# Loading flags earlier, holding back two blocks and halving the last expert pair's blocks in a two-layer encoder kernel

## The chip, the cores and the metric

The kernel runs on one core of one Trainium2 chip. The metric is the device time of one execution in microseconds (us), lower is better. A run is compared by the median of several executions.

## What is computed

Two layers of an encoder on 256 tokens of width 2048, in float32. Each layer normalises its input, projects it with one wide matrix, runs three mixers side by side (an attention, a dilated attention, an mLSTM), projects their outputs back and adds them to the residual. Then a mixture of 16 experts in 4 groups follows, of which each token uses two of one group:

```python
for l in range(DEPTH):                       # DEPTH = 2
    xn = rms_norm(x, norm_mix[l])
    ... = jnp.split(xn @ w_in[l], split_at, axis=-1)
    x = x + jnp.concatenate([y_mla, y_dil, y_ml], axis=-1) @ w_out[l]
    x = x + hier_moe(rms_norm(x, norm_ffn[l]), ...)

def hier_moe(x, wg, bg, we, be, w_gate, w_up, w_down):
    ...                                      # comb: two weights for each token, 16 experts
    h = jax.nn.silu(x @ w_gate[e]) * (x @ w_up[e])       # 2048 -> 512, for each expert e
    h = h * comb[..., None]
    return jnp.einsum('bsef,efd->bsd', h, w_down)        # 512 -> 2048
```

All weights of all experts are read in each layer: 16 experts of 12 MB.

## The kernel before

Everything is written out by hand for each engine, with semaphores between them; the program has five instruction streams and no planner at run time.

**The expert stage.** The experts are handled in eight pairs (`i` from 0 to 7; the code's `NE // 2 - 1` is pair 7, the last). For each expert at most `CAP` = 64 tokens are gathered into the rows of one tile, so that a pair fills 128 rows, the two experts' products running side by side on the two halves of TensorE's columns. A pair reads twelve blocks of 2 MB, each 16 KB on each of 128 partitions. Their names give matrix, half, expert of the pair and pair: `g00_7` and `g01_7` are the first half of the gate matrices of the two experts of pair 7, `u00_7`, `u01_7` of the up matrices, then `g10_7`, `g11_7`, `u10_7`, `u11_7`, and `dn00_7`, `dn01_7`, `dn10_7`, `dn11_7` for the down projection. TensorE works them in the order g0, u0, g1, u1, then dn0 and dn1: `expert(n, i)` runs 32 products in 4 `quarters` on each of two blocks (64 matmuls), and the down projection 32 matmuls on each two blocks, into the banks `dy0` to `dy3`. In between lie the scatter of the pair before (`scatter(i - 1, ...)`) and transposes. After the last pair follows its own scatter, `scatter(7, ...)`, in which DVE adds each bank to `X` (L2088).

**Blocks and buffers.** The blocks go through nine buffers in turn: six slots of `ring` and spare room in `XN`, `PR` and `BIAS`. SyncE (SP) issues all the loads in one queue in the order of use: `load(name, l, src)` waits until the buffer's last reader is through (`empty`), then starts the transfer (L670, L671). TensorE waits for a block with `block_in(name)`. `g11_7` lies in `XN` and waits for the end of `dy1` of pair 6, `u11_7` in `ring` and waits for `dy3` of pair 6, `dn11_7` in `ring` and waits for the end of `u0` of pair 7. The first pair's successors come already in smaller pieces of 4 or 8 KB a partition (`load_piece`).

**The next layer's first blocks.** `c0`, `c1` and `c2` (1.5 MB each) hold the latent columns of the next layer's input matrix. `c0` comes in four transfers as soon as `u0_7` is through (L684), `c1` and `c2` after `u1_7` and `dy1_7`. Behind them in SP's queue stands a wait on the first bank of the last scatter, `sc0_7`; then `up`, `mu0`, `mu1` and so on.

**The sweep.** If an expert got more than 64 tokens, a slow path (`with pe.If(due > 0)`, two nested stretches of code with a loop over the 16 experts) does them again. With these inputs it isn't taken: each engine waits for the flags, loads two values from SBUF into registers and jumps over that code. On TensorE this stands between the last pair and the last scatter:

```python
wait_alone(pe, *after("flags", l))
runs, due = sweep_due(pe)          # two register loads from SBUF
with pe.If(due > 0):
    ...
```

The flags are computed once a layer, ahead of pair 0. SP, ACT and DVE have the same three steps at the end of their own part of the layer.

Of the kernel before, what the change touches and what calls it, by code (L numbers as in the profile page):

```python
# [53 lines left out]
NE = NG * EPG  # L54


CAP = 64
# [273 lines left out]
def plan_slots():  # L331
# [23 lines left out]
    for j, name in enumerate(EXPERT):  # L355
# [8 lines left out]
IN_PIECES = {"dn01_0": "g0", "dn10_0": "g0", "dn11_0": "u0", "g00_1": "u0",  # L364
             "g01_1": "g1", "u00_1": "g1", "u01_1": "u1", "g10_1": "u1"}

DIAGONAL = (((0, 0, 0), (S, 1, 1)), ((0, 0, 0), (S, 1, 1)))
ACROSS = ((P, 1, 0), (P, 0, 1))

# [24 lines left out]
def build(nc, a, consts, onehot, lncount, out):  # L394
    with ExitStack() as ctx:
# [135 lines left out]
        dve_steps, act_steps = sem("dve_steps"), sem("act_steps")  # L531
        par_in, small_in = sem("par_in"), sem("small_in")
        pieces_in = {name: sem(f"pieces_in_{name}") for name in IN_PIECES}
        x_out, x_back = sem("x_out"), sem("x_back")
        x_in, c0_in = [sem(f"x_in{q}") for q in range(4)], [sem(f"c0_in{q}") for q in range(3)]
        const_in, bias_in, bias_out, pos_in, rw_in, done = map(
# [124 lines left out]
        @block.sync  # L661
        def _(sp):
            sp.dma_start(par[:, :, :], a["params"]).then_inc(par_in, 16)
            def load_x(q):
                sp.dma_start(X[:, 4 * q:4 * q + 4, :], a["x_t"][:, 4 * q:4 * q + 4, :]).then_inc(x_in[q], 16)

            def load(name, l, src, width=SLOT):
                due = empty(name, l)
                if due:
                    sp.wait_ge(*due)  # L670
                sp.dma_start(slot(name)[:, 0:width], src).then_inc(slot_full[SLOTS.where(name)], 16)  # L671

            def load_gate(j, l):

                load(f"g0{j}_0", l, a["moe_w_gate"][l, j, 0])

            for l in range(DEPTH):
                due, part = empty("c0", l), KT // 4 * LAT[0][1]
                if due:
                    sp.wait_ge(*due)  # L680
                for q in range(4):
                    if l == 0:
                        load_x(q)
                    sp.dma_start(slot("c0")[:, q * part:(q + 1) * part], a["w_lat0"][l][:, q * part:(q + 1) * part]).then_inc(  # L684
                        c0_in[q] if q < 3 else slot_full[SLOTS.where("c0")], 16)
                for j in (1, 2):
                    load(f"c{j}", l, a["w_lat12"][l, j - 1], width=KT * LAT[j][1])

                if l:
                    sp.wait_ge(*ready(f"sc0_{NE // 2 - 1}", l - 1))  # L690
                load("up", l, a["w_up"][l], width=3 * W_D + 1024)
                for j in range(W_M // CH):
                    load(f"mu{j}", l, a["w_main"][l, 3 * W_D // CH + j])
                load("mw", l, a["w_mqk"][l], width=UC)
                for j in range(3 * W_D // CH):
                    load(f"m{j}", l, a["w_main"][l, j])
                for j in range(3 * W_D // CH, N_SEQ):
                    load(f"m{j}", l, a["w_main"][l, W_M // CH + j])
                for j in range(N_OUT):
                    if j == 5:  # L700
                        sp.wait_ge(*copied(f"do{H_D // 2 - 1}", l))
                        sp.dma_start(w_rt.rearrange("p k c -> p (k c)"), a["w_router"][l]).then_inc(rw_in, 16)
                        load_gate(0, l)
                    load(f"A{j}", l, a["w_out_a"][l, j], width=2 * HALF_A)
                    if j == 6:
                        load_gate(1, l)
                for u in range(N_BPAIR):
                    load(f"B{u}", l, a["w_out_b"][l, u], width=4 * HALF_B)
                gate, up, down = a["moe_w_gate"], a["moe_w_up"], a["moe_w_down"]
                source = {"dn01_0": down[l, 1, 0], "dn10_0": down[l, 0, 1], "dn11_0": down[l, 1, 1], "g00_1": gate[l, 2, 0],  # L710
                          "g01_1": gate[l, 3, 0], "u00_1": up[l, 2, 0], "u01_1": up[l, 3, 0], "g10_1": gate[l, 2, 1]}

                def load_piece(reader, q):

                    pieces = PIECES[reader]
                    n = SLOT // pieces
                    last = q == pieces - 1
                    sp.wait_ge(*(ready(f"{reader}_0", l) if last else after(f"{reader}_piece", l, q)))
                    for name, src in source.items():
                        if IN_PIECES[name] == reader:  # L720
                            sp.dma_start(slot(name)[:, q * n:(q + 1) * n], src[:, q * n:(q + 1) * n]).then_inc(
                                slot_full[SLOTS.where(name)] if last else pieces_in[name], 16)

                for i in range(NE // 2):
                    for half in range(2):
                        for n, w in (("g", gate), ("u", up)):
                            for j in range(2):
                                if (n, half, i) != ("g", 0, 0) and f"{n}{half}{j}_{i}" not in IN_PIECES:
                                    load(f"{n}{half}{j}_{i}", l, w[l, 2 * i + j, half])
                    for half in range(2):  # L730
                        for j in range(2):
                            if f"dn{half}{j}_{i}" not in IN_PIECES:
                                load(f"dn{half}{j}_{i}", l, down[l, 2 * i + j, half])
                    if i == 0:
                        for q in range(4):
                            load_piece("g0", q)
                            load_piece("u0", q)
                        for n in ("g1", "u1"):
                            for q in range(2):
                                load_piece(n, q)  # L740

                def half_of(w, e, half):

                    return a[w][l, :, half].rearrange("e p c -> e (p c)")[bass.ds(e, 1), :].rearrange("e (p c) -> (e p) c", p=P)

                wait_alone(sp, *after("flags", l))
                runs, due = sweep_due(sp)
                with sp.If(due > 0):
                    with sp.Fori(0, NE) as e:
                        sp.wait_ge(sweep_dve, runs * SWEEP_DVE + 4 + e * 2)  # L750
                        for n, (w, half) in enumerate(SWEEP_BLOCKS):
                            sp.dma_start(ring[:, n, :], half_of(w, e, half)).then_inc(sweep_load, 16)
                    wait_alone(sp, sweep_dve, runs * SWEEP_DVE + SWEEP_DVE)
            for q in range(4):
                for k in range(2):
                    sp.wait_ge(*copied(f"sc{2 * q + k}_{NE // 2 - 1}", DEPTH - 1))
                sp.dma_start(out[:, 4 * q:4 * q + 4, :], X[:, 4 * q:4 * q + 4, :]).then_inc(done, 16)
            sp.wait_ge(done, 16 * 4)
# [55 lines left out]
        def _(pe):  # L814
# [206 lines left out]
            for l in range(DEPTH):  # L1021
# [220 lines left out]

                def block_in(name):

                    if name in IN_PIECES:
                        pe.wait_ge(pieces_in[name], 16 * (PIECES[IN_PIECES[name]] - 1) * (l + 1))
                    pe.wait_ge(*loaded(name, l))

                def expert(n, i, quarters=range(4)):
# [3 lines left out]
                    if 0 in quarters:  # L1253
                        for j in range(2):
                            block_in(f"{n}{j}_{i}")
                        pe.wait_ge(*freed(name, l))
                    for q in quarters:
                        if n == "g0":
                            pe.wait_ge(*copied(f"gx{q}_{i}", l))
                        for k in range(4 * q, 4 * q + 4):  # L1260
                            for j in range(2):
                                own_rows = slice(j * CAP, (j + 1) * CAP)
                                last = mm(bank(name)[own_rows, 0:CH], XG[:, k, own_rows], w[j][:, k, :], k == 0, k == KT - 1)
                        if q == 3:
                            last.then_inc(*made(name))
                        elif i == 0 and (q + 1) % (4 // PIECES[n]) == 0:
                            last.then_inc(*signal(f"{n}_piece"))
# [27 lines left out]
                for q in range(4):  # L1295
                    expert("g0", 0, (q,))
                    expert("u0", 0, (q,))
                    if q < 2:
                        gather(0, (q + 2,))
                for i in range(NE // 2):  # L1300
                    if i:
                        expert("g0", i)
                        expert("u0", i)
# [30 lines left out]
                    for half in range(2):  # L1334
# [2 lines left out]
                        w = [slot(f"dn{half}{j}_{i}").rearrange("p (k c) -> p k c", k=4) for j in range(2)]  # L1337
                        for j in range(2):
                            block_in(f"dn{half}{j}_{i}")
                        for q in range(2):  # L1340
                            name = f"dy{2 * half + q}_{i}"
                            pe.wait_ge(*freed(name, l))
# [3 lines left out]
                                    last = mm(bank(name)[own_rows, :], hs[:, k, own_rows], w[j][:, k, q * 512:(q + 1) * 512], k == 0, k == 3)  # L1346
                            last.then_inc(*made(name))

                wait_alone(pe, *after("flags", l))
                runs, due = sweep_due(pe)  # L1350
                with pe.If(due > 0):

                    i = NE // 2 - 1
# [1187 lines left out]
```

## Time and profile before

| | |
|---|---|
| median of 3 runs | 1839.46 us (1835.03, 1839.46, 1840.03) |
| the profiled execution | 1839.08 us |
| its span, first to last instruction | 1837.3 us |
| TensorE (PE) busy | 1818.3 us, 99% |
| mean granted TensorE clock | 0.996 |
| DMA traffic | 546.91 MB, 298 GB/s over the span |

Layer 0 ends near 925 us, and the eight pairs take about 57 us each in either layer. TensorE is busy nearly all the time, so what matters is where its few idle microseconds lie. Where the profile says "issue", the engine waited for nothing whose end the profile could name. All times are us from the start of the span.

### The profile page before, as it was taken

The page shows a single profiled execution, that of the slowest core. Times are in us where ns is not written, and L with a number is a line of the kernel's source. Part 1 is how long each engine was busy: PE and PEld are TensorE (multiplying, and loading weights), DVE is VectorE, ACT ScalarE, POOL GpSimd, SP SyncE. Part 2 cuts the span into 40 slices and gives each one's busy share as a digit, 9 for nine tenths or more (in the row PEclk, how much of TensorE's full clock was granted, in tenths as well). Part 3 has the DMA queues.
Part 4 walks back from the last instruction along what each step waited for, and adds up shares of the span by engine and source line. Part 5 has one row for each costly group of instructions (what it writes and reads, how often), then busy time and mean ns, then how long its engine had stood idle before and what let it go on. Part 6 is the DMA issues. An engine that isn't in the chain of part 4 may idle for free.

```text
span 1837.3 us, 28234 instructions
## 1 busy us (share of the span) xinstructions
PE 1818.3 (99%) x12238; PEld 1381.0 (75%) x12238; DVE 736.8 (40%) x1531; ACT 314.3 (17%) x846; POOL 13.9 (1%) x27
## 2 busy tenths in 40 slices
PE   9999999999999999999899999999999999999999
PEld 8788887899665667666597888878996666666655
DVE  3477665676202122021235775656761021221123
ACT  3123222212101111011021231222121111111010
POOL 1000000000000000000000000000000000000000
PEclk9999999999999999999999999999999999999999
DMA  9333343447999999999873342444579999999996
GB/s 386 152 147 134 153 167 143 184 170 276 359 424 422 426 427 428 427 427 428 358 292 143 138 171 116 166 179 148 207 275 360 422 423 427 427 428 427 428 427 266
DMA packets 47407, 546.91 MB, mean 298 GB/s; under 512 B 5424, under 2 KB 5552, under 8 KB 13616
## 3 DMA queue, kind: packets, MB, share of 16 engines
q1 hardware_dynamic: 44784, 531.47, 70.5%
q0 software_dynamic: 2496, 13.57, 2.0%
q8 instruction: 102, 1.67, 0.4%
q14 instruction: 25, 0.20, 0.0%
HBM read 540.78 MB, written 4.24 MB: 297 GB/s over the span
## 4 chain that ended last, share of the span: by engine, by line
PE 98%; DVE 1%; issue 1%; DMA 0%; SPq 0%; DVEq 0%
PE ps L816 94%; PE ps L870 1%; PE ps L1174 1%; PE ps L1275 1%; PE ps L886 0%; DMA ring<-in_w_lat 0%; PE ps L878 0%; PE ps L1329 0%; DVE XN L1955 0%; DVE ring L1905 0%; DVE ring L1850 0%; DVE ring L1840 0%; PE ps L1082 0%; PE ps L1055 0%; DVE X L1938 0%
## 5 line engine op out<-in xcount | busy, mean ns | idle before, releaser
L816 PE MATMUL ps<-ring,scr 128*64 128x256 f32 (+2 forms) x3488 | 625.1, 423 | 4.1 <-issue 4.1
L816 PEld LDWEIGHTS ps<-ring,scr 128*64 128x64 f32 (+1 forms) x3488 | 337.1, 138 | 215.2 <-issue 123.8
L816 PE MATMUL ps<-ring,XN 128*128 128x256 f32 (+2 forms) x1184 | 243.9, 363 | 2.0 <-DMA ring<-in_w_lat 2.0
L816 PEld LDWEIGHTS ps<-ring,XN 128*128 128x128 f32 x1184 | 212.4, 191 | 22.4 <-issue 2.9
L816 PE MATMUL ps<-ring,X 128*128 128x256 f32 x896 | 200.6, 379 | 0.0
L816 PE MATMUL ps<-XN,ring 128*128 128x128 f32 (+1 forms) x1312 | 196.0, 306 | 0.9 <-DVE X L1938 0.9
L816 PEld LDWEIGHTS ps<-XN,ring 128*128 128x128 f32 x1312 | 180.2, 191 | 14.1 <-issue 3.1
L816 PEld LDWEIGHTS ps<-ring,X 128*128 128x128 f32 x896 | 169.6, 190 | 22.7
L816 PE MATMUL ps<-PR,scr 128*64 128x256 f32 (+2 forms) x704 | 173.8, 402 | 0.0
L2124 DVE TENSOR_TENSOR v_mla<-scr,ps 128x256 f32<-128x256 f32 x32 | 13.5, 421 | 390.6 <-PE ps L816 390.6
L816 PE MATMUL ps<-BIAS,scr 128*64 128x256 f32 (+1 forms) x608 | 157.2, 414 | 0.0
L816 PE MATMUL ps<-XN,scr 128*64 128x256 f32 (+1 forms) x480 | 141.4, 451 | 0.0
L816 PE MATMUL ps<-PR,prob 128*128 128x256 f32 x512 | 119.0, 386 | 5.4 <-issue 5.4
L816 PE MATMUL ps<-v_mla,PR 128*128 128x128 f32 x1024 | 119.2, 276 | 1.0 <-DVE v_mla L2080 1.0
L816 PEld LDWEIGHTS ps<-v_mla,PR 128*128 128x128 f32 x1024 | 116.2, 192 | 5.1 <-issue 5.1
L816 PEld LDWEIGHTS ps<-PR,scr 128*64 128x64 f32 (+1 forms) x704 | 98.0, 144 | 25.6 <-issue 3.4
L816 PEld LDWEIGHTS ps<-PR,prob 128*128 128x128 f32 x512 | 95.9, 192 | 24.5 <-issue 12.5
L2148 DVE COPY prob<-ps 128x512 f32<-128x512 f32 x32 | 22.1, 691 | 207.9 <-PE ps L816 207.9
L816 PEld LDWEIGHTS ps<-BIAS,scr 128*64 128x64 f32 x608 | 81.8, 137 | 29.5 <-issue 2.9
L2451 ACT ACTIVATE scr<-ps,par 128x128 f32<-128x128 f32 x240 | 64.7, 407 | 219.2 <-PE ps L816 219.2
L2088 DVE TENSOR_TENSOR X<-X,ps 128x512 f32<-128x512 f32 x128 | 87.9, 687 | 32.6 <-PE ps L816 31.7
L816 PEld LDWEIGHTS ps<-XN,scr 128*64 128x64 f32 x480 | 65.1, 137 | 34.2 <-issue 25.0
(276 smaller groups left out, 1451.1 us busy)
## 6 DMA issues: line engine op xcount, KB each, us to landing
ring<-in_moe_w_gate SPq DMA_DIRECT2D x42, 2048.0 KB, 20.5
ring<-in_moe_w_down SPq DMA_DIRECT2D x38, 2048.0 KB, 22.6
ring<-in_w_main SPq DMA_DIRECT2D x36, 2048.0 KB, 9.4
ring<-in_moe_w_up SPq DMA_DIRECT2D x36, 2048.0 KB, 19.4
ring<-in_w_out_a SPq DMA_DIRECT2D x16, 1280.0 KB, 5.7
PR<-in_moe_w_up SPq DMA_DIRECT2D x10, 2048.0 KB, 16.0
XN<-in_moe_w_down SPq DMA_DIRECT2D x10, 2048.0 KB, 18.7
BIAS<-in_moe_w_up SPq DMA_DIRECT2D x10, 2048.0 KB, 18.6
```

The lines of the kernel that those rows point to most:

```text
L816: return pe.matmul(o, lhsT, rhs, start=start, stop=stop, skip_group_check=True)
L870: last = pe.transpose(bank(name)[:, (kt * NT + t) * P:(kt * NT + t + 1) * P], prob[:, u % 2, j, t, kt * P:(kt + 1) * P], ident)
L1174: last = pe.transpose(bank(f"xt{j}")[:, q * P:(q + 1) * P], X[:, 4 * g + q, t * P:(t + 1) * P], ident)
L1275: last = pe.transpose(bank(name)[:, q * 2 * CAP:(q + 1) * 2 * CAP], gated[:, (2 * half + q) * P:(2 * half + q + 1) * P], ident)
L2088: dve.tensor_tensor(x, x, bank(name), ALU.add).then_inc(*read(name))
L2124: dve.tensor_tensor(gated[:, half * CH:(half + 1) * CH], sgs[:, half * CH:(half + 1) * CH], bank(f"u{half}_{i}")[0:2 * CAP, 0:CH], ALU.mul ...
L2148: dve.tensor_copy(Y[:, n * 512:(n + 1) * 512], bank(f"dy{n}_{i}")[0:2 * CAP, :]).then_inc(*read(f"dy{n}_{i}"))
L2451: ins = act.activation(XG[:, 4 * n + k, :], bank(name)[:, k * 2 * CAP:(k + 1) * 2 * CAP], ACT.Copy, scale=pcol(l, R_FFN + 4 * n + k))
```

## The change

It has three parts.

1. TensorE waits for the flags and loads the two registers ahead of the last pair, and not after it. The jump itself stays where it was.
2. SP's wait on `sc0_7` of the layer before stands ahead of `c1` and `c2`, and not behind them. `c0` stays ahead of it.
3. The twelve blocks of the last pair come as 24 transfers of 1 MB (8 KB a partition), always the first halves of the two experts' blocks and then their second halves. TensorE waits for the first halves, runs quarters 0 and 1, waits for the second halves and goes on. In the down projection of that pair the loops change places: `k` is outside and the two banks inside, so that its first half needs only the first halves of the blocks; both banks are then done together at its end.

```diff
+TAIL = {f"{n}{j}_{NE // 2 - 1}" for n in ("g0", "u0", "g1", "u1", "dn0", "dn1") for j in range(2)}
...
+                if l:
+                    sp.wait_ge(*ready(f"sc0_{NE // 2 - 1}", l - 1))
                 for j in (1, 2):
                     load(f"c{j}", l, a["w_lat12"][l, j - 1], width=KT * LAT[j][1])
 
-                if l:
-                    sp.wait_ge(*ready(f"sc0_{NE // 2 - 1}", l - 1))
                 load("up", l, a["w_up"][l], width=3 * W_D + 1024)
...
+                def load_halves(n, w):
+
+                    for half in range(2):
+                        for j in range(2):
+                            name = f"{n}{j}_{NE // 2 - 1}"
+                            if half == 0:
+                                sp.wait_ge(*empty(name, l))
+                            part = slice(half * (SLOT // 2), (half + 1) * (SLOT // 2))
+                            sp.dma_start(slot(name)[:, part], w[j][:, part]).then_inc(
+                                halves_in[f"{n}{j}"] if half == 0 else slot_full[SLOTS.where(name)], 16)
+
-                for i in range(NE // 2):
+                for i in range(NE // 2 - 1):
...
+                e = NE - 2
+                for n, w, half in (("g0", gate, 0), ("u0", up, 0), ("g1", gate, 1), ("u1", up, 1), ("dn0", down, 0), ("dn1", down, 1)):
+                    load_halves(n, [w[l, e + j, half] for j in range(2)])
...
                 def block_in(name):
 
+                    if name in TAIL:
+                        pe.wait_ge(halves_in[name.split("_")[0]], 16 * (l + 1))
+                        return
...
                     for q in quarters:
+                        if q == 2 and i == NE // 2 - 1:
+                            for j in range(2):
+                                pe.wait_ge(*loaded(f"{n}{j}_{i}", l))
...
                 for i in range(NE // 2):
+                    if i == NE // 2 - 1:
+                        wait_alone(pe, *after("flags", l))
+                        runs, due = sweep_due(pe)
...
+                        if i == NE // 2 - 1:
+                            names = [f"dy{2 * half + q}_{i}" for q in range(2)]
+                            for name in names:
+                                pe.wait_ge(*freed(name, l))
+                            for k in range(4):
+                                if k == 2:
+                                    for j in range(2):
+                                        pe.wait_ge(*loaded(f"dn{half}{j}_{i}", l))
+                                for q, name in enumerate(names):
+                                    for j in range(2):
+                                        own_rows = slice(j * CAP, (j + 1) * CAP)
+                                        last = mm(bank(name)[own_rows, :], hs[:, k, own_rows], w[j][:, k, q * 512:(q + 1) * 512], k == 0, k == 3)
+                                    if k == 3:
+                                        last.then_inc(*made(name))
+                            continue
...
-                wait_alone(pe, *after("flags", l))
-                runs, due = sweep_due(pe)
                 with pe.If(due > 0):
```

## Rows read from the trace of the kernel before

**Rows 1.** The page: TensorE's busy time and the waits of TensorE.
```profile
PE 1818.3 (99%) x12238; PEld 1381.0 (75%) x12238; DVE 736.8 (40%) x1531; ACT 314.3 (17%) x846; POOL 13.9 (1%) x27
...
PE ps L816 <- issue: 9.5, 6, 4.9
```
**Rows 2.** Chain that ended last, layer 0: start, us, what.
```profile
873.03 1.89 issue
874.92 7.13 PE ps L816 x64
...
904.04 0.28 issue
904.32 7.09 PE ps L816 x32
911.41 4.90 issue
```
**Rows 3.** The same chain, layer 1.
```profile
1787.72 1.70 issue
...
1818.54 0.20 issue
1818.74 7.09 PE ps L816 x32
1825.83 0.53 issue
```
**Rows 4.** SP's issues in order of time.
```profile
852.40 0.33 SPq L671 DMA_DIRECT2D XN<-in_moe_w_gate  x1
...
866.54 6.86 SPq L671 DMA_DIRECT2D ring<-in_moe_w_down  x2
875.16 1.76 SPq L684 DMA_DIRECT2D ring<-in_w_lat  x4
```
**Rows 5.** Issues, KB, us to landing: of 852.4, 873.0, 892.9 and 904.1; page's c0.
```profile
XN<-in_moe_w_gate SPq DMA_DIRECT2D x1, 2048.0 KB, 22.4
...
ring<-in_moe_w_down SPq DMA_DIRECT2D x1, 2048.0 KB, 31.2
...
ring<-in_w_lat SPq DMA_DIRECT2D x1, 1472.0 KB, 18.6
...
ring<-in_w_lat SPq DMA_DIRECT2D x1, 1472.0 KB, 12.4
...
ring<-in_w_lat SPq DMA_DIRECT2D x8, 384.0 KB, 19.5
```
**Rows 6.** Windows: length, busy time of each engine, granted clock, DMA share, GB/s.
```profile
453.00:512.00 59.00, 58.38 (x474) 42.05 (x471) 13.55 (x55) 13.04 (x34) 0.00 (x0) 0.97 0.94 368
...
480.00:500.00 20.00, 20.00 (x182) 13.92 (x179) 3.48 (x12) 1.79 (x6) 0.00 (x0) 1.00 1.02 415
...
625.00:682.00 57.00, 57.00 (x426) 36.67 (x424) 10.60 (x23) 6.21 (x20) 0.00 (x0) 1.00 1.01 427
...
873.00:875.00 2.00, 0.11 (x4) 0.11 (x4) 1.31 (x5) 0.00 (x0) 0.00 (x0) 1.00 0.94 401
...
916.00:918.00 2.00, 1.69 (x4) 1.45 (x5) 0.00 (x0) 0.00 (x0) 0.00 (x0) 0.54 0.04 8
918.00:920.00 2.00, 2.00 (x7) 1.59 (x7) 1.12 (x3) 0.51 (x1) 0.00 (x0) 0.61 0.40 80
```
**Rows 7.** DMA queues, share of 16 engines: windows 912.25:912.50, then 1823.75:1824.00.
```profile
q8 instruction: 1, 0.02, 55.0%
...
q8 instruction: 1, 0.02, 24.5%
```
**Rows 8.** Timeline, last scatter of layer 0, next layer's first products; last scatter of layer 1.
```profile
916.31 8.75 PE L816 MATMUL ps<-PR,prob 128*128 128x256 f32 x32 [4.90 <-issue]
924.90 20.54 PE L816 MATMUL ps<-ring,XN 128*128 128x192 f32 x128
...
1826.36 7.14 PE L816 MATMUL ps<-PR,prob 128*128 128x256 f32 x32 [0.53 <-issue]
```

More of the change, by code:

```diff
@@ L533, in build @@
         pieces_in = {name: sem(f"pieces_in_{name}") for name in IN_PIECES}
+        halves_in = {f"{n}{j}": sem(f"halves_in_{n}{j}") for n in ("g0", "u0", "g1", "u1", "dn0", "dn1") for j in range(2)}
         x_out, x_back = sem("x_out"), sem("x_back")
```

## The prediction

> **What bounds the kernel now.** I read the page first: TensorE is busy 99% of the span [rows 1]. An edit that takes away no matmul can therefore win only TensorE's idle time, or time in which it runs below its full clock. So the next view is the waits by engine: "issue" holds 9.5 us in six waits, the longest 4.9 us [rows 1]. The chain of waits, cut to the end of each layer, says where they lie. In layer 0: 1.89 us at 873.03, 0.28 us at 904.04, 4.90 us at 911.41 [rows 2]. In layer 1 the same three places: 1.70, 0.20 and 0.53 us [rows 3]. Their sum is 9.50, so these six are all of it, and all lie in or just behind the last pair, which is where the diff works.
>
> What are they? The first stands ahead of 64 matmuls, the form of an `expert` call; by the order in the code it is g1_7, which reads `g11_7` out of `XN`. SP issued that block at 852.40 [rows 4] and it landed 22.4 us later [rows 5], at 874.8; TensorE went on at 874.92. So it is a late block. The stage as a whole asks for more than the DMA engines give: twelve blocks of 2.097 MB are 25.2 MB, at 427 GB/s [rows 6] 58.9 us, while TensorE needs some 57 us for a pair. The lead shrinks from pair to pair and is used up in the last one. `dn11_7`, issued when u0_7 ended (873.03), landed 31.2 us later [rows 5], at 904.2, against a restart at 904.32: the 0.28 us is a late block too.
>
> [...]
> [...]
>
> **Part 3, the halves.** In g1_7 the blocks land one behind the other, (904.2 - 874.8) / 6 = 4.9 us apart. Today TensorE needs both whole. In halves the order is first, first, second, second, so both first halves are in one block's time earlier, at 869.9, and the last second half at 874.8. TensorE arrives at 873.03, works quarters 0 and 1 for 7.13 / 2 = 3.6 us and asks for the second halves at 876.6. Both waits are met: 1.89 us goes, in layer 1 1.70. What is late next? Everything behind comes 1.9 us earlier: dn1 starts at 902.1, its first halves land at 899.3, its second ones at 904.2 and are asked for at 902.1 + 7.09 / 2 = 905.7. So 0.28 and 0.20 go too. Sum: 4.07 us.
>
> What does it cost? SP waits for the second block's buffer before it issues the first block's second half, up to 14 us later than now. But the transfers land 20 to 30 us after their issue [rows 5], so there is always work queued and the engines don't run dry: nothing. Twelve more issues at about 0.4 us each lie in SP's idle time: nothing. The transposed loops have the same 32 matmuls; dy0 is ready 3.5 us later, but its only reader is the last scatter 7 us on, and dy2 is read from the scatter's fifth bank, 3.5 us in: nothing. Rows of 8 KB might move slower than rows of 16 KB. The nearest row is 480 to 500 us, with the pieces of 4 and 8 KB: 415 GB/s against 427 [rows 6], 2.8% slower. Over the last pair's twelve blocks that is 1.6 us at the end, where the margin is 905.7 - 904.2 = 1.5: I take 0, the upper bound is 0.2 us a layer. The other end is the whole stretch with such pieces, 453 to 512, at 368 GB/s [rows 6], but part of it has its engines unasked (share 0.94); see the rivals.
>
> [...]
>
> **Part 2, `c1` and `c2` behind the last scatter's first bank.** TensorE now ends its products at 911.41 - 1.89 - 0.28 = 909.2, and by layer 1's lead the fetch wants to start at 907.3. `c0` (4 x 384 KB = 1.57 MB, 3.7 us) is through at about 904.2 + 3.7 = 907.9. So the packet starts between 907.3 and 907.9, takes 0.98 us, and with 1.6 us of lag TensorE restarts between 909.9 and 910.5: 0.7 to 1.3 us in place of 4.90. Part 1 starts the fetch earlier still (below). I take 0.8. Lowest 0; highest 4.9, if the fetch is late for another reason. With a pause this short the clock stays: in the 1.89 us of 873.03 it was 1.00 [rows 6]. So 1.61 us goes as well.
>
> What does the delay cost? `c1` is issued when sc0_7 is done, about 911.1, on an empty queue, and `c1`, `c2`, `up` and `mu0` follow one another. `c1` was first read about halfway in the 20.5 us of products that begin at 924.90 [rows 8], at 935, now at about 929.3; 1.5 MB need 3.5 us and some 2 us to land, about 917. `c2`, 3.5 us behind, is read 10 us after. Nothing. Behind the moved wait stand only `c1` and `c2`; `up` and the rest were behind it already. `up`, `mu0` start 7 us of data later in the queue but 7 us earlier in time, and `mu0` is read past 950.
>
> **Part 1, the flags.** The wait is met since pair 0. The two register loads stand in no row of TensorE. SP's do: the second of its two issues of 866.54 begins no earlier than 873.03 and ends at 873.4, and after wait, loads and jump it issues `c0` at 875.16 [rows 4]: 1.76 us at most for all of it. On TensorE they lie under a lead of 1.9 us, which is what was left after the loads in layer 1, so at the head of the last pair I take 0; bounds 0 and 1.76 a layer. At the jump they are gone, so the fetch starts earlier: layer 1's 0.53 shrinks, I take 0.2 left (bounds 0 and 0.53).
>
> [...]
>
> **Sum.** 4.07 + (4.90 + 0.53) + 1.61 = 11.11 us, less 0.8 + 0.2 left = 10.1 us. The profiled execution took 1839.08 us: 1829.0. Its time is 0.4 us below the median of the runs, so I say 1829.2. The runs themselves lie 5 us apart (1835.03 to 1840.03), and 0.3%, 5.5 us, is about what a measurement can tell from no change.
>
> **The rivals.**
> - *The jump's stall stays.* The fetch may be late for itself, since the same jump costs only 0.53 us in layer 1 where code may lie otherwise in its packets, or because `c0`'s stragglers hold it as `c2` did. Then only 4.07 us go: 1835.0. For it: it is one fetch, seen twice. Against it: packet ends and restarts match in both layers, and the slow packet lies among `c1` and `c2`. Chance 0.15.
> - *The flags' loads become a new wait* at the head of the last pair, 1.76 us in each layer: 1829.2 + 3.5 = 1832.7. For it: SP took that long. Against it: TensorE's lead. Chance 0.08.
> - *The halves don't take effect,* because the second-half waits or straggling engines bring the same delay: 11.11 - 4.07 - 1.0 = 6.0 us gained, 1833.1. Chance 0.07.
> - *The halves slow the DMA engines,* the other side. From a slowdown of 2.5% on (905.7 against 904.2 over 58.6 us), each per cent costs 0.59 us a layer. It decides from 11% on, 384 GB/s. At 368 GB/s it is 16%, costs 2 x 58.6 x 0.135 = 15.8 us and ends at 1845. For it: that row of the pieces' stretch. Against it: 415 GB/s in the busy part of it. Chance 0.04.
>
> **How the numbers follow.** The forecast has 0.62, the four rivals 0.34, and 0.04 is left for a time like that of before. The likeliest one's own range is 1826 to 1832. The whole range takes in the flags' rival, the halves' and the stall's: 1825.5 to 1835.5, with the slower side outside. Faster by over 0.3% (below 1833.9): 0.62 + 0.08 + half or more of 0.07 + a share of the stall's, 0.79. Same: 0.16. Slower: 0.05.
>
> **What the profile will show.** The chain has no piece "issue" of over 0.3 us near 873 and 1787; between the down products and the last scatter of layer 0 under 2 us are left; the granted clock there stays 1.00 and that scatter takes 7.1 us; q8's packet is about 1 us long. `c1` and `c2` are issued after 910. The DMA engines carry 415 GB/s or more in the last pair. The prediction is wrong if a new wait stands at the head of the last pair, at quarter 2, or ahead of `c1`'s products, or if the fetch still starts after TensorE's last product.

## The result and the profile after

The changed kernel takes 1828.91 us (median of 5 runs, 1827.06 to 1830.23) against 1839.46 us. The ratio to before is 0.9946, with a 95% interval of 0.9929 to 0.9963: by the ratio about 9.9 us less. Measured again later on another chip it was 0.9947 (0.9931 to 0.9962). The forecast was 1829.2 us. The profiled execution of after has a span of 1827.1 us against 1837.3.

The page and TensorE's waits: where "issue" held 9.5 us in six waits [rows 1], it holds 1.3 us in two.
```profile
PE 1815.7 (99%) x12238; PEld 1376.0 (75%) x12238; DVE 737.1 (40%) x1531; ACT 313.9 (17%) x846; POOL 13.9 (1%) x27
...
PE ps L834 <- issue: 1.3, 2, 0.9
```
The chain that ended last around the last pair of layer 0, answering to [rows 2]:
```profile
844.31 34.60 PE ps L834 x256
878.91 0.37 PE ps L1299 x2
...
904.33 0.01 issue
904.35 3.65 PE ps L834 x16
908.00 0.40 issue
908.40 2.40 PE ps L834 x10
910.80 0.89 issue
911.68 23.36 PE ps L834 x137
```
and of layer 1, answering to [rows 3]:
```profile
1801.87 10.45 PE ps L834 x48
1812.32 0.11 issue
1812.43 10.81 PE ps L834 x48
```
The pair's gate and up products now run without a gap (256 matmul records in 34.60 us). Of the jump's 4.90 us in layer 0 there remain 0.40 us ahead of the last scatter and, new, 0.89 us inside it. In layer 1 the 0.53 us at the jump are gone: the 0.11 us at 1812.32 stand in the middle of dn1 (behind them come 16 of its records and the 32 of the scatter), and the second half of its last block landed at 1812.30. The scatter itself starts without a wait:
```profile
1816.08 7.14 PE L834 MATMUL ps<-PR,prob 128*128 128x256 f32 x32
```

SP's issues, and landing of `c1` and `c2`:
```profile
880.53 9.40 SPq L687 DMA_DIRECT2D ring<-in_w_lat  x4
909.53 1.14 SPq L674 DMA_DIRECT2D ring<-in_w_lat  x2
...
ring<-in_w_lat SPq DMA_DIRECT2D x2, 1472.0 KB, 8.6
```
They come after the jump, land at 916.09 and 920.49 (8.6 us is the mean of the two; `c1` takes 6.6 us, where the prediction had 3.5 and some 2), and TensorE works on without a pause to 935. c1's products begin some 10 us behind 916.54 (timeline, first products of the next layer, with the last scatter ahead of them):
```profile
908.40 2.40 PE L834 MATMUL ps<-PR,prob 128*128 128x256 f32 x10 [0.40 <-issue]
911.68 5.02 PE L834 MATMUL ps<-PR,prob 128*128 128x256 f32 x22 [0.89 <-issue]
916.54 8.78 PE L834 MATMUL ps<-ring,XN 128*128 128x192 f32 x53
```
The windows show the clock at 1.00 through both short pauses, where [rows 6] had 0.54 and 0.61, and the DMA engines at 411 GB/s over the last pair (the same stretch of before: 425):
```profile
845.00:905.00 60.00, 59.99 (x408) 32.77 (x406) 10.56 (x21) 2.56 (x5) 0.00 (x0) 1.00 0.99 411
...
907.00:909.00 2.00, 1.60 (x9) 0.70 (x6) 0.69 (x1) 0.60 (x1) 0.00 (x0) 1.00 0.07 17
909.00:911.00 2.00, 1.80 (x9) 1.24 (x7) 0.76 (x2) 0.08 (x1) 0.00 (x0) 1.00 0.27 47
```
The instruction queue q8, in the quarter microseconds from 905.25 and from 908.75, has packets of 1.38 and 1.35 us. They end near 906.7 and 910.3, 1.7 and 1.4 us ahead of the restarts at 908.40 and 911.68. So the second pause looks like the fetch of the next packet of code; e6 and v1 test that.
```profile
q8 instruction: 1, 0.02, 34.6%
...
q8 instruction: 1, 0.02, 33.8%
```

**How to compare the traces.** Spans of single executions also differ by chance in places that the change doesn't touch: the granted clock dips at 5 to 15, near 455 and near 1370 us in some and not in others (at 8 to 9: 0.61 in before, 1.00 in after; at 455 to 460: 0.66 in before, 1.00 in e1 to e5; at 1370 to 1375: 0.66 in before, 1.00 in e2). The traces of the changed kernel differ so too (0.89 at 455 to 460 in after, 1.00 in its repetition). So I cut every trace at the same instructions: the transposes `sw_6` and `sw_7` of the last two pairs and the first product of the next layer. The table holds differences of their start times in us; "else" is all the rest of the span. The last column is the ratio to before of the timed runs.

| kernel | L0: sw_6 to sw_7 | L0: sw_7 to next layer | L1: sw_6 to sw_7 | L1: sw_7 to end | else | ratio (95%) |
|---|---|---|---|---|---|---|
| before | 51.68 | 28.26 | 51.50 | 26.16 | 1679.7 | 1 |
| after | 49.57 | 23.04 | 49.58 | 25.61 | 1679.3 | 0.9946 (0.9929, 0.9963) |
| after, again | 49.57 | 24.16 | 49.58 | 25.32 | 1676.0 | 0.9947 (0.9931, 0.9962) |
| e1: part 1 | 51.17 | 24.57 | 50.97 | 26.49 | 1680.0 | 0.9985 (0.9975, 0.9996) |
| e2: part 2 | 51.42 | 23.41 | 52.41 | 26.56 | 1676.3 | 0.9989 (0.9979, 0.9998) |
| e3: part 3 | 49.57 | 29.88 | 49.57 | 27.56 | 1679.9 | 0.9990 (0.9979, 1.0001) |
| e4: parts 2, 3 | 49.57 | 23.56 | 49.57 | 27.11 | 1677.2 | 0.9971 (0.9959, 0.9982) |
| e5: parts 1, 3 | 49.57 | 28.20 | 49.57 | 25.19 | 1677.4 | 0.9976 (0.9966, 0.9985) |
| e6: after, code moved | 49.58 | 21.80 | 49.58 | 25.20 | 1680.2 | 0.9957 (0.9940, 0.9974) |
| e7: after, no jump | 49.57 | 21.58 | 49.57 | 25.33 | 1676.7 | 0.9947 (0.9930, 0.9964) |
| e8: after, c0 held | 49.58 | 21.44 | 49.58 | 25.21 | 1677.4 | 0.9954 (0.9938, 0.9971) |
| e9: down blocks whole | 49.58 | 26.41 | 49.57 | 28.20 | 1677.8 | 0.9986 (0.9974, 0.9997) |
| e10: split, unused | 51.81 | 23.57 | 53.85 | 25.25 | 1678.8 | 0.9985 (0.9974, 0.9995) |
| v1: c0 held, warm-up | 49.58 | 27.52 | 49.58 | 25.41 | 1679.1 | 0.9973 (0.9962, 0.9984) |

From before to after the four stretches lose 2.11, 5.22, 1.92 and 0.55 us, 9.80 in all, and the rest 0.4. Each row is one execution, while the ratio comes from several, so a difference between two rows need not be that of the typical execution.

### The profile page after: what moved, and what is told of

Its sections match the earlier page's. It is cut to its first block, busy times and chain, and to the rows that moved or that the text cites. A ratio compares the mean times of both kernels' runs of the same rounds, so it can differ in the third digit from the quotient of the medians.

```text
span 1827.1 us, 28274 instructions
## 1 busy us (share of the span) xinstructions
PE 1815.7 (99%) x12238; PEld 1376.0 (75%) x12238; DVE 737.1 (40%) x1531; ACT 313.9 (17%) x846; POOL 13.9 (1%) x27
## 4 chain that ended last, share of the span: by engine, by line
PE 98%; DVE 1%; issue 0%; DMA 0%; SPq 0%; ACT 0%; DVEq 0%
PE ps L834 95%; PE ps L888 1%; PE ps L1299 1%; PE ps L904 0%; PE ps L896 0%; DMA ring<-in_w_lat 0%; PE ps L1356 0%; DVE XN L1995 0%; DVE ring L1945 0%; PE ps L1192 0%; DVE ring L1890 0%; DVE ring L1880 0%; DVE X L1978 0%; PE ps L1100 0%; PE ps L1073 0%
```

## The experiments

**e1, part 1 alone.**
```diff
+                    if i == NE // 2 - 1:
+                        wait_alone(pe, *after("flags", l))
+                        runs, due = sweep_due(pe)
...
-                wait_alone(pe, *after("flags", l))
-                runs, due = sweep_due(pe)
```


> Part 1 alone: TensorE loads the flags ahead of the last pair, all else as before. If the long stall of layer 0 is the instruction fetch that shares the DMA engines with c1 and c2, it keeps 3 to 5 of its 4.90 us, the clock dips again behind it, and the time is within 1.5 us of before (about 1838.5). If the register loads or the wait on the flags are what takes long while the DMA engines are full, the stall falls under 1 us, the scatter takes 7.1 us again and the time is about 1833.5. In both cases the late blocks keep their 1.89, 1.70, 0.28 and 0.20 us.

Measured 0.9985, some 2.7 us less. Its chain in layer 0, with `c1` and `c2` under way as before:
```profile
903.22 1.23 issue
904.45 7.09 PE ps L816 x32
911.54 1.87 issue
```
The pause is 1.87 us, between the two expectations, and there is no dip behind it. In layer 1 there is none at all:
```profile
1814.11 1.07 issue
1815.17 14.21 PE ps L816 x64
```
The fetch tells why. In layer 1 the dn1 products start at 1815.17 and the fetch 3.6 us later (1818.75). In e2, without part 1, it is 5.1 us (1811.16, 1816.25), and in before 5.0. So the wait and the two register loads take about 1.5 us of the lead, the time by which the fetch begins ahead of the end of TensorE's last product (in layer 1 3.4 us in e1, 1.9 in e2). At the head of the last pair no pause appears in either layer.

**e2, part 2 alone.** Its diff is the change's on SP.

> Part 2 alone: c1 and c2 wait for the first bank of the last scatter. If the fetch shares the DMA engines with them, the stall of 4.90 us falls to 0.5 to 1.5 us, the scatter behind it runs at full clock in 7.1 to 8 us, and the time is 5 to 6 us lower, about 1834. If the stall is that of the jump or of the flags whatever the traffic, it stays at 3 to 5 us and the time at about 1839. The late blocks keep their 4.07 us in both.

The jump's pause is 0.74 us and the scatter behind it takes 7.15 us: as expected of the traffic. In layer 1, where part 2 does nothing, it is 0.86 us.
```profile
901.39 1.20 issue
902.60 7.09 PE ps L816 x32
909.68 0.74 issue
910.42 24.72 PE ps L816 x142
```
But the runs win 2 us (0.9989), not 5 to 6. The one trace of before had a bad pause of 4.90 us and a dip. That the typical execution has less of it is likely, but isn't shown: there is no second trace of before.

**e3, part 3 alone.** Its diff is the change's halves and down loops.

> Part 3 alone: the last pair's blocks in halves. The late blocks' 1.89, 1.70, 0.28 and 0.20 us go in any case. If the restart of layer 0 is tied to the end of c1's and c2's traffic, TensorE only comes to the jump 2.2 us earlier and waits there as much longer: a stall of some 6 to 7 us, and only layer 1's 1.9 us are won, about 1837.5. If the stall has a length of its own, 4.9 us, all 4.07 us are won: about 1835.

The pair stretches are 49.57 us in both layers, so the halves do their work. The next stretch gives most of it back: 29.88 us against 28.26, 1.62 of the 2.11 us won, and in layer 1 1.40 of 1.92.
```profile
909.22 5.04 issue
914.25 20.80 PE ps L834 x99
...
1823.60 1.90 issue
1825.50 7.16 PE ps L834 x32
```
The restart at 914.25 follows a fetch packet that begins in the quarter microsecond from 911.00, 2 us after TensorE's last product, and the clock dips again (0.50 at 914 to 918), so that the scatter takes 9.94 us. TensorE came earlier and waited. The layer 1 pause was not expected: 1.90 us, though no traffic is there. In this trace dn1 also waited for its second halves, 0.17 us in layer 1 (landed 1819.82) and 0.58 in layer 0 (timeline):
```profile
905.57 3.65 PE L834 MATMUL ps<-ring,scr 128*64 128x512 f32 x16 [0.58 <-DMA ring<-in_moe_w_down]
```
Layer 1's fetch begins 1.0 us ahead of TensorE's last product (1822.56 against 1823.60), in before 2.0 us. It is 1.0 us in e4 too, where dn1 waits for nothing, so the late half isn't what shortened the lead; which part of the halved loops does is open.

**e4, parts 2 and 3.** The changed kernel with e1's edit undone.

> Parts 2 and 3 without part 1. If the traffic was the cause, the time is within 1 us of the changed kernel's (1828.9 to 1830), and the jump's stall of layer 0 is at most 0.7 us longer than the 0.40 us of the changed kernel. If the early register loads had an own share, the stall in either layer is 1 to 2 us longer and the time 1831 to 1833.

0.9971. Layer 0 pauses 1.18 and 0.86 us, layer 1:
```profile
1814.25 1.76 issue
1816.01 7.16 PE ps L834 x32
```
So with the halves and late flag loads the jump costs 1.76 to 1.90 us in layer 1, against 0.53 and 0.86 without the halves. Part 1 has an own share, larger than I gave it. The runs are 4.4 us above the changed kernel's 0.9947, with some 3.5 us of noise on that; the one trace, with a span of 1827.0 us against the changed kernel's 1827.1, doesn't show where more than layer 1's 1.5 us would lie.

**e5, parts 1 and 3.** The changed kernel with SP's wait behind `c1` and `c2` again.

> Parts 1 and 3 without part 2: c1 and c2 come as early as before. If their traffic is what holds the fetch, layer 0's jump costs 2.5 to 4.5 us again, in spite of the early flags (part 1 alone left 1.87 us, with TensorE arriving 2.6 us later), and the clock dips if the pause reaches 4 us; sw_7 to the next layer's first product takes 25.5 to 28 us against 23.04 in the changed kernel, and the time is 1832 to 1834. If the early flags alone cured layer 0, it is 23 to 24 us and the time within 1 us of the changed kernel's. Layer 1 has no pause at its jump in either case.

As the traffic says: 28.20 us against 23.04 and 24.16, ratio 0.9976. Both fetches are hit, and the clock falls to 0.67 (915 to 920) after pauses of 2.24 and 2.81 us, well under the 4 us of the expectation, which was the author's estimate (1.87 us in e1 without a dip, 4.90 in before with one):
```profile
907.48 2.24 issue
...
912.12 2.81 issue
```
The packets themselves are short, 1.07 and 1.06 us (quarter microseconds from 907.00 and 912.25):
```profile
q8 instruction: 1, 0.02, 26.8%
...
q8 instruction: 1, 0.02, 26.6%
```
What the traffic of `c1` and `c2` takes is their start. The first begins 0.4 us ahead of TensorE's last product, in the changed kernel 2.65 us. The second begins 2.66 us after the restart (912.38, with the DMA engines at 325 GB/s from 912 to 914); in the nine other runs with a restart at the jump of layer 0 (before, after and its repetition, e1 to e4, e6, v1) the next packet begins 0.5 to 0.6 us after it.

Layer 1 has no pause at its jump. With e4 this shows that neither parts 1 and 3 nor parts 2 and 3 do the work of all three. Parts 1 and 2 without the third were not run; e10 comes nearest.

**e6, the code moved by 40 instructions.**
```diff
-            pe.wait_ge(ones_set, 2)
+            for _ in range(80):
+                pe.wait_ge(ones_set, 2)
             keep_running(0, 10)
```
The page counts 28314 instructions against the changed kernel's 28274, 40 more for 80 waits. They don't fit into the idle start: TensorE's first warm-up product begins at 5.43 us and not at 1.09, the first block's at 9.82 and not at 6.94.

> The changed kernel with 80 waits that are already met at the head of TensorE's stream, in its idle start: 40 instructions more, so that everything behind lies 40 instructions further in the fetched packets. In the changed kernel a pause of 0.89 us cuts layer 0's last scatter after 10 of 32 matmuls, and a fetch ends 1.5 us ahead of its end. If it is the end of a packet, it goes (the boundary falls ahead of the jump's target) and that scatter runs through in 7.1 to 7.3 us; the time is 0.9 us lower. If it is the wait for a bank or a copy, it stays after the same 10 matmuls.

The pause inside the scatter is gone, 0.56 us at the jump are left:
```profile
910.91 7.14 PE L834 MATMUL ps<-PR,prob 128*128 128x256 f32 x32 [0.56 <-issue]
```
So the 0.89 us were the end of a code packet; v1 adds to this. The stretch is 21.80 us. The ratio, 0.9957, can't be told from the changed kernel's.

**e7, no jump.** TensorE's `with pe.If(due > 0)` block, its flag loads and the jump are taken out. This leaves the sweep out on TensorE.

> The changed kernel without the sweep's code, flag loads and jump on TensorE (this leaves the sweep out of the kernel; it isn't taken with these inputs). What is left of the jump is 0.40 + 0.89 us in layer 0 and 0.11 us in layer 1: 1.4 us less if all of it is the jump. If the fetches only disturb by chance, the same pauses stay. It also gives the floor: parts 1 and 2 can't do better than this.

21.58 us in layer 0 and no pause at the jump or in the scatter: the floor, 1.46 us below the changed kernel's trace. (dn1 waits 0.15 us for its second halves.) In layer 1 it is 25.33 against 25.61. The ratio is 0.9947, so this is below what the runs can tell.

**e8, c0 held back too.** SP's wait stands ahead of `c0`.
```diff
+                if l:
+                    sp.wait_ge(*ready(f"sc0_{NE // 2 - 1}", l - 1))
                 due, part = empty("c0", l), KT // 4 * LAT[0][1]
```


> The changed kernel with c0 held back behind the last scatter's first bank as well. If c0's traffic still disturbs the fetch, the 0.40 us of layer 0 go and the packet takes 0.98 us in place of 1.38 us. Against that, c0's first quarter is issued near 909.5 and lands 3 to 4 us later, ahead of its first product at 916.5, so it costs nothing by that; if its quarters come late behind one another (1.57 MB, 3.7 us and 2 us to land) they are in by 915.5. Expected: within 0.5 us of the changed kernel's. If a quarter comes late, TensorE waits between the scatter and the first products, 1 us or more.

No pause at the jump, 21.44 us, and `c0`, issued at 908.59, is not late. The packets are short again (quarter microseconds from 904.50 and 907.50, 0.88 and 0.93 us):
```profile
q8 instruction: 1, 0.02, 21.9%
...
q8 instruction: 1, 0.02, 23.3%
```
The first begins 2.9 us ahead of TensorE's last product and not 2.65, and is 0.5 us shorter. That fits c0's traffic as the source of the rest, in one trace; v1 holds `c0` back as well and pauses 1.78 us, so it isn't shown. The ratio is 0.9954, the same as the changed kernel's within the noise.

**After, again.**

> The changed kernel once more, on the chip of the other three, as their measure. By the first measurement 0.9946 of before (0.9929 to 0.9963), some 10 us less. The pair stretches last to next-to-last transposes (sw_6 to sw_7) take 49.6 us in both layers, and layer 0's way from sw_7 to the next layer's first product 23 to 24 us.

0.9947. The pauses in layer 0 are 2.13 and 0.52 us, so what is left there varies from run to run: together 2.65 against 1.29. The packet ahead of the first is 1.96 us long (quarter microsecond from 904.50) and begins while another one of q8 (903.76 to 904.84) still runs.
```profile
q8 instruction: 1, 0.02, 49.0%
```

**e9, gate and up blocks in halves, down blocks whole.** `TAIL` and `load_halves` lose `dn0` and `dn1`, and the old loops stand for them.

> The changed kernel with the last pair's down blocks whole again, transfers and loops; only its gate and up blocks come in halves. If the halved down blocks were worth no more than the 0.28 and 0.20 us that stood at dn1 in the trace of before, the time is 0.5 us above the changed kernel's. With the earlier stalls gone and the engines 2 to 3% slower in small transfers the last block is later against TensorE than before: then 1.5 to 2.5 us stand at dn1 in each layer and the time is 3 to 5 us above.

0.9986: nearly all is gone. dn1 waits 2.5 us in each layer. In layer 0 the clock dips behind it (0.88 at 900 to 905, 0.78 at 905 to 910), in layer 1 it stays at 1.00 behind an equal pause:
```profile
892.87 0.29 issue
...
900.25 2.49 issue
...
1803.78 0.24 issue
...
1811.11 2.51 issue
```

**e10, split transfers whose halves aren't used.** `block_in` waits for both halves, quarter 2 for nothing, and the down loops are the old ones.

> The changed kernel with the last pair's transfers still in halves, but TensorE waits for both halves of both blocks before it starts on them, and the down loops are as before. It gives the price of the smaller transfers alone. If halves cost nothing on the DMA engines, the first wait (g1) is that of before, 1.2 to 2.6 us in the traces so far, and the pair stretch 51.0 to 52.4 us. If they move at 415 GB/s against 427 (2.8%), g1's blocks land 0.8 us later and dn1's 1.5 us later in all: 52 to 53 us for the stretch and 1.5 to 2.5 us at dn1.

Pair stretches 51.81 and 53.85 us (before: 51.68 and 51.50), the latter with a dip to 0.67. The waits are 2.01 us at g1 and 1.48 at dn1 in layer 0 and 2.36 at g1 in layer 1, about what the slower transfers were expected to bring. So splitting alone gains nothing there; its use does.

**v1, meant to be the fastest.** e8's edit and four more warm-up matmuls.
```diff
-            keep_running(0, 10)
+            keep_running(0, 14)
```


> A version meant to be faster than both: the changed kernel with c0 held back behind the last scatter's first bank as well, and with 14 in place of 10 warm-up matmuls at the start, so that TensorE's idle time ahead of the first block is under 1 us and its clock doesn't dip there. Expected: no pause at the jump in layer 0, 21.5 us from sw_7 to the next layer's first product in place of 23.0, and granted clock 1.00 in the first 15 us; together 1.5 to 3 us below the changed kernel's, 1826 to 1827.5. If the clock's dips are by chance wherever TensorE pauses, the warm-up does nothing and 1.5 us are left; if the added matmuls delay the first product, it loses up to 0.5 us.

It missed: 0.9973, slower than the changed kernel. The clock at the start stayed at 1.00, but layer 0 has
```profile
908.83 1.78 issue
...
911.27 2.42 issue
```
The four matmuls are 16 instructions (28290 in the trace against 28274) and move the code behind them. The second pause now comes after 2 records of the scatter, not after 10: 8 matmul records earlier, each with its weight load, so by just these 16 instructions (the page has 12246 of either against 12238). With e6 that shows that this pause sits at a fixed place in the code, the end of a packet. The fetch for the jump falls on two packets at once (from 906.00 and 906.25, 2.3 and 1.5 us long) behind the last down block (landed 905.04). No weight traffic slowed them: from 905.25 to 911 they are all that the DMA engines moved.
```profile
DMA packets 2, 0.03 MB, mean 6 GB/s; under 512 B 0, under 2 KB 0, under 8 KB 0
```
dn1's second halves are late by 0.40 us here as well. That the place of the code brought the two packets together is likely, but e8's edit with another place was not tried again, so how much of v1's loss it is stays open.

## Why the prediction was right, point by point

- **What bounds it.** Right: in the pair of traces the pauses fell from 9.50 to 1.40 us and the scatter of layer 0 from 8.75 to 7.42 us (its pause left out), together 9.4 of the 10.2 us between the spans.
- **Part 3.** 1.89 and 1.70 us at g1 were to go; the stretches lost 2.11 and 1.92. Of the 0.28 and 0.20 us at dn1 0.01 and 0.11 are left. The slowdown of the engines was taken from the pieces' row, 2.8%; 411 against 425 GB/s is 3.3%. The rival of the slow halves fell. An issue was taken at 0.4 us; SP's issues of the halves take 2.1 us each (four in 8.67 us from 870.11), which cost nothing, since the blocks landed when they were forecast (the last at 904.21). The transfers of 1 MB, queued from SP, moved at 411 GB/s.
- **What is late next.** The margin for dn1 was mis-sized. The last half landed at 904.21 as forecast (904.2), but TensorE asked for it at 904.33 and not at 905.7: it reached the last pair a microsecond earlier than in before. So 0.1 us was left and not 1.5, and in e3, e7 and v1 it waited 0.58, 0.15 and 0.40 us. That this cost next to nothing in the changed kernel's traces is luck. Halving the down blocks was needed all the same: e9 shows that with whole down blocks 2.5 us would have stood there in each layer, 5.0 in both against the 0.48 us of before. Halving gate and up alone would only have moved the stall.
- **Part 2.** Right in mechanism: e3 and e5 show the fetch held by the traffic, e2 and e4 show it free. I took 0.8 us left in layer 0; 1.29 and 2.65 us were left in two traces. Two things were missed. I counted one fetch; the scatter needs a second one, whose place e6 moved (0.89 and 0.52 us). And I took its packet at 0.98 us; it took 1.39 and 1.96, so that in the repeated trace the jump alone paused 2.13 us. That the packet ran "at half the speed" because of `c1` and `c2` isn't shown: before has two packets that overlap (911.94 to 913.14, 912.45 to 914.65), while in e5 single ones took 1.07 us beside the same transfers. What e5 shows them to take is the start. The sum's 1.61 us is what the 32 products of the last scatter of before take longer in layer 0, behind the pause and at the low clock, than in layer 1 ([rows 6], [rows 8]). Of it 1.3 to 1.6 went: the 32 products take 7.15 to 7.4 us without a dip (pauses left out), against 8.75 in before and 9.94 in e3. "With a pause this short the clock stays" held here, but is no rule: see the last section.
- **Part 1.** The place was right (nothing at the head of the pair, and nothing left at layer 1's jump where I took 0.2), but the step "layer 1's 0.53 shrinks" mis-sized the term. The loads take 1.5 us of lead. With the halves and late loads the pause grows to 1.76 and 1.90 us, so part 1 is worth about 1.5 us in layer 1 (27.11 to 25.61), not 0.33; in layer 0 the traces show no such share (23.56 against 23.04 and 24.16). The sum didn't feel it, since only the state with all three parts was predicted.
- **The rivals.** The jump's stall did not stay, and the flags made no new wait. "It is one fetch, seen twice" was a fair doubt: e1 and e2 each win only 2 to 3 us in the runs, where e2 had been expected to win 5 to 6.
- **Additivity, and some luck.** The prediction summed terms read at one trace. The single parts gave 0.9985, 0.9989 and 0.9990, together 6.6 us, and all three 9.9; with some 2 us of noise on each, the runs alone don't prove the difference. The traces show why it is to be expected: time won ahead of a pause tied to the traffic is waited away at it (e3). The total came out to a fraction of a microsecond, its split among the parts did not. e10 has parts 1 and 2 with the halves unused (and their price) and wins 2.8 us in the runs, give or take 2, where the terms of those parts say 6.0. Using the halves on top wins 7 us, give or take 3, where their term says 4.07; g1's wait alone lies between 1.17 and 2.61 us from trace to trace.
- **The signs.** The chain, the clock and the order of the fetch were as forecast. Missed by a little: the packet is 1.4 us and not 1, `c1` is issued at 909.53 and not after 910, the last pair carries 411 GB/s and not 415; in the repeated trace 2.65 us are left in layer 0 and not under 2. A slip without effect: 1829.0 and 0.4 are 1829.4, not 1829.2.

## What to carry to other kernels

When several pauses stand one behind the other, ask of each whether it has a length of its own or an end of its own; one with an end of its own swallows what is won ahead of it (in e3 the stretch with the fetch took back 1.62 of 2.11 us), so it must be cured together with it. A jump over code needs its own look in the instruction queue's packets: keep register loads out of the stretch just ahead of it (here they took 1.5 us of lead) and keep big transfers out of the time of its fetch (28.20 us with `c1` and `c2` there in e5, 23.04 and 24.16 without). Before believing a difference of a few microseconds between two traces, cut both at the same instructions.

## What the hardware showed beyond that

- A pause at the jump or in the scatter is the packet's length, plus 1.3 to 1.7 us from its end to the restart (19 restarts in 11 traces; one more, in v1, took 2.25), less the lead with which the fetch begins. In layer 1 that lead is 1.9 to 2.0 us with late flag loads (before, e2) and 3.4 with early ones (e1); with the halved down loops it is 1.0 to 1.1 (e3, e4) and 2.4 to 2.7 (after and its repetition, e5, e6, e8).
- Most packets take 0.9 to 1.1 us, in e1 and e5 also with `c1` or `c2` moving (1.07, 1.07 and 1.06 us). Longer ones aren't explained by traffic alone: e3 has one of 1.43 us in layer 1 on idle engines. The three longest (2.20 in before, 1.96 in the repeated after, 2.32 in v1) each overlap another packet of q8, the last one on idle engines.
- Shifting the whole stream by a few instructions moved a code packet's end out of the scatter in e6 (by 40, 0.89 us went) and to another place in it in v1 (by 16, 2.42 us stand there).
- Layer 1 of the changed kernel fetches at 1813.57, 2.5 us ahead of its jump at 1816.1, and so pauses for nothing; e6 and e8 do the same (1812.82, 1809.70).
- The pause at the start and the clock: 1.98 us idle ahead of the first block went with a clock of 0.61 at 8 to 9 us in before, 1.49 us with 1.00 in the repeated after; yet the 1.89 us of 873.03 kept 1.00 [rows 6]. The length of a pause alone doesn't decide: 1.87 us at the start of e8 went with 0.50, 2.61 us at g1 in layer 1 of e2 with 1.00, and of e9's equal waits at dn1 (2.49, 2.51) only the first had a dip behind it. Such dips at the start, near 455 and near 1370 us may be much of the 5 us by which runs of one kernel differ; no run separates that.
